# Dividing the weighted sums of a head pair, in place of the probabilities, by the softmax sums

**Profiler page.** One profiled execution on the slowest core, in us unless ns is written; L12 is line 12 of the kernel. 1 busy time (PEld: TensorE's weight loads), 2 busy tenths in 40 slices (PEclk: granted clock), 3 DMA queues, 4 the chain that ended last, 5 costly groups with the idle time before them and its releaser, 6 DMA issues.

```text
span 349.9 us, 5188 instructions; the slowest of 8 cores (343.7 to 349.9 us)
## 1 busy us (share of the span) xinstructions
PE 315.2 (90%) x1868; PEld 269.6 (77%) x1868; DVE 241.3 (69%) x337; ACT 192.5 (55%) x291; POOL 177.6 (51%) x82
## 2 busy tenths in 40 slices
PE   3976899998999699999999897887999899899991
PEld 3854799886798599988989896766888688688881
DVE  2499256656449752247577645758799999999866
ACT  4452276664861452546534435656787577777740
POOL 2246046272555469296520816935267677667600
PEclk9999699999999999999999999999999999999997
DMA  7887533012353050504410296999489999999901
GB/s 154 272 235 232 192 124 120 3 45 75 122 183 118 11 211 33 174 19 162 134 47 5 68 293 239 273 308 374 152 281 311 328 317 334 330 340 325 352 4 60
DMA packets 19678, 64.37 MB, mean 184 GB/s; under 512 B 3260, under 2 KB 3260, under 8 KB 19652
## 3 DMA queue, kind: packets, MB, share of 16 engines
q1 hardware_dynamic: 19652, 64.03, 56.4%
HBM read 63.46 MB, written 0.56 MB: 183 GB/s over the span
## 4 chain that ended last, share of the span: by engine, by line
PE 42%; DVE 21%; issue 14%; ACT 10%; DMA 6%; POOL 5%; SPq 0%; DVEq 0%; ACTq 0%; POOLq 0%
PE ps L1024 11%; PE ps L1026 11%; PE ps L1025 11%; DVE x_t L855 4%; DMA raw<-xt 3%; DMA raw_late<-w_gu 2%; ACT w_hi L650 2%; PE ps L1046 2%; PE ps L1179 2%; POOL x_t L615 2%; DVE k_parts L870 2%; ACT k_parts L664 2%; DVE probs L796 2%; DVE pt_parts L973 2%; DVE probs L804 1%
## 5 line engine op out<-in xcount | busy, mean ns | idle before, releaser
L615 POOL TENSOR_TENSOR w_lo<-raw,w_hi 128x1024 fp32r<-128x1024 f32 (+2 forms) x30 | 74.5, 2486 | 71.7 <-ACT w_hi L650 71.6
L855 DVE TENSOR_TENSOR x_t<-raw,x_t 128x1024 fp32r<-128x1024 f32 (+1 forms) x34 | 55.2, 1632 | 14.5 <-ACT x_t L650 14.5
L1024 PE MATMUL ps<-w_hi,x_t 128*128 128x256 f32 (+1 forms) x192 | 54.5, 284 | 0.5 <-DVE v_parts L892 0.5
L1026 PE MATMUL ps<-w_hi,x_t 128*128 128x256 f32 (+1 forms) x192 | 54.0, 281 | 0.0
L1025 PE MATMUL ps<-w_lo,x_t 128*128 128x256 f32 (+1 forms) x192 | 53.9, 281 | 0.0
L650 ACT ACTIVATE w_hi<-raw 128x1024 fp32r<-128x1024 f32 (+2 forms) x40 | 40.1, 1012 | 23.5 <-PE ps L1026 12.3
L1024 PE MATMUL ps<-x_t,w_hi 128*128 128x512 f32 x96 | 41.1, 429 | 9.1 <-DVE x_t L855 9.0
L650 ACT ACTIVATE x_t<-raw 128x1024 fp32r<-128x1024 f32 (+1 forms) x41 | 40.1, 993 | 13.7 <-DMA raw<-xt 8.3
L1026 PE MATMUL ps<-x_t,w_lo 128*128 128x512 f32 x96 | 39.1, 408 | 0.0
L1025 PE MATMUL ps<-x_t,w_hi 128*128 128x512 f32 x96 | 39.1, 407 | 0.0
L1024 PEld LDWEIGHTS ps<-w_hi,x_t 128*128 128x128 f32 x192 | 36.3, 189 | 0.8 <-DVE v_parts L892 0.7
(11 more groups left out here) (130 smaller groups left out, 729.2 us busy)
## 6 DMA issues: line engine op xcount, KB each, us to landing
raw<-w_gu SPq DMA_DIRECT2D x22, 512.0 KB, 8.4
raw_late<-w_gu SPq DMA_DIRECT2D x22, 512.0 KB, 8.4
raw<-w_feat SPq DMA_DIRECT2D x16, 512.0 KB, 3.6
raw<-w_down SPq DMA_DIRECT2D x14, 512.0 KB, 7.8
raw<-w_out SPq DMA_DIRECT2D x8, 512.0 KB, 4.5
raw_late<-w_down SPq DMA_DIRECT2D x8, 512.0 KB, 8.3
raw<-xt SPq DMA_DIRECT2D x5, 512.0 KB, 5.3
raw<-w_v SPq DMA_DIRECT2D x4, 512.0 KB, 3.4
```

The costliest lines, as they stand in the source:

```text
L615: pool.tensor_tensor(lo, raw, hi.bitcast(F32), ALU.subtract).then_inc(lo_pool, 1)
L855: dve.tensor_tensor(lo, raw, hi.bitcast(F32), ALU.subtract).then_inc(lo_dve, 1)
L1024: pe.matmul(dst, w[0], v[0], start=first, stop=False)
L1026: return pe.matmul(dst, w[1], v[0], start=False, stop=last)
```

**Timings so far.**

| what | value |
|---|---|
| median of 3 runs | 353.6 us (352.68 to 357.39) |
| profiled execution, slowest core, span | 349.9 us |
| other cores, span | 343.7 to 349.6 us |
| TensorE busy | 315.2 us (90%) |
| VectorE busy | 241.3 us (69%) |
| ScalarE busy | 192.5 us (55%) |
| GpSimd busy | 177.6 us (51%), x82 instructions |
| HBM | 183 GB/s over the span |

**Computes.**

```python
def forgetting_attention(q, k, v, log_f):          # the dilated heads: the same with a bias and three windows
    ...
        z = (jnp.einsum('bhqd,bhkd->bhqk', q_blk, k).astype(jnp.float32) * scale
             + (c_blk[..., :, None] - cum[..., None, :]))
        z = jnp.where(k_pos[None, :] <= q_pos[:, None], z, -jnp.inf)
        p = jax.nn.softmax(z, axis=-1)
        return jnp.einsum('bhqk,bhkd->bhqd', p.astype(v.dtype), v)
...
    mixed = jnp.concatenate([merge_heads(out_a), merge_heads(out_b), merge_heads(out_c),
                             out_d.astype(x.dtype)], axis=-1)
    return mixed @ w_out
```

**Change tried.** GpSimd no longer multiplies the probabilities by the reciprocals; the turns wait for the exponential instead. For each softmax pair a step `r` is added: two products on TensorE take the reciprocals of the two heads, each spread over 64 columns, against the identity, and give a 128x128 array that holds the reciprocal of every query on all rows of its head. VectorE copies it to `mix_den`, and in `mix` multiplies the pair's sum by it before ScalarE and VectorE split the sum. The steps for pairs 2 and 3 stand in the second and sixth quanta of kind 2 and take part in the rotation of the banks; those for pairs 4 and 5 stand between the halves of the output projection and use one fixed bank.

```diff
+                if kind == 2 and sub in (2, 6):
+                    s += [("r", 2 + sub // 4), ("evac", "r", 2 + sub // 4)]
...
+        if sub in (2, 6):
+            s += [("r", 4 + sub // 4), ("evac", "r", 4 + sub // 4)]
...
+BANK.update({("r", pr): BANK["v", 2, ST - 1] for pr in (4, 5)})
...
+        mix_den = sb(persistent, "mix_den", [P, P])
...
-                elif what == "norm":
-                    hd = a[0]
-                    p = probs[:, hd % 4, :]
-                    pool.wait_ge(rden_ready, hd - 4 + 1)
-                    pool.tensor_tensor(p, p, rden[:, hd % 4:hd % 4 + 1].broadcast_to([P, S]), ALU.mult)\
-                        .then_inc(probs_ready, 1)
...
-                    act.wait_ge(mix_summed, pr + 1)
+                    if pr < 2:
+                        act.wait_ge(mix_summed, pr + 1)
+                    else:
+                        act.wait_ge(mix_scaled, pr - 1)
...
+                    elif a[0] == "r":
+                        dve.tensor_copy(mix_den[:, :], bank[:, 0:P]).then_inc(evac_lo, 1)
...
+                    if hd >= 8:
+                        dve.wait_ge(done, DONE["r", hd // 2 - 2])
                     dve.reciprocal(rden[:, c], den[:, c]).then_inc(rden_ready, 1)
...
+                    if pr >= 2:
+                        dve.wait_ge(evac_lo, TASK["r", pr] + 1)
+                        dve.tensor_tensor(mix_sum[:, :], mix_sum[:, :], mix_den[:, :], ALU.mult)\
+                           .then_inc(mix_scaled, 1)
...
+                elif what == "r":
+
+                    pr = a[0]
+                    c = 2 * pr % 4
+                    pe.wait_ge(rden_ready, 2 * pr - 2)
+                    bank_free(st)
+                    for h in range(2):
+                        op = pe.matmul(ps[own_rows(h), BANK[st], 0:P], rden[:, c + h:c + h + 1].broadcast_to([P, HD]),
+                                       ident[:, :], start=True, stop=True)
+                    op.then_inc(done, 1)
...
-                    pe.wait_ge(probs_ready, 2 * pair + 2)
+                    if pair < 2:
+                        pe.wait_ge(probs_ready, 2 * pair + 2)
+                    else:
+                        pe.wait_ge(exp_done, 2 * pair - 2)
```

More of the change, by code:

```diff
@@ L212, in plan @@
             used = [st]
+        elif what == "r":
+            used = []
         elif what == "down":
@@ L433, in layer @@
         mix_crossed, mix_half, mix_summed = sem("mix_crossed"), sem("mix_half"), sem("mix_summed")
+        mix_scaled = sem("mix_scaled")
         own_loaded, rows_loaded = sem("own_loaded"), [sem("rows_loaded0"), sem("rows_loaded1")]
```

**Outcome.** The kernel now needs 0.73% more time.

The changed kernel takes 356.74 us in the median of 21 runs, against 354.74 us for the kernel before in 21 runs beside it. The ratio is 1.0073, with a 95% interval from 1.005 to 1.0095: slower, by about 2.6 us (0.0073 x 354.74; 1.8 to 3.4 us), and within 2%. The three runs of before that the prediction knew had a median of 353.6 us; over 21 runs it is 1.1 us higher.

A forecast was written before the change was run, and what follows sets the result against it. It took TensorE to bound the kernel where the change acts, busy 29.85 of 30 us. Costs of 0.8 + 0.35 + 0.7 less 1.3 gave +0.5 us: 354.0 us, within 351.5 and 356.5 in 8 cases of 10.

The forecast's parts named there:

- GpSimd's 15 us are no gain, except at one place: Eight GpSimd passes, 15.2 us in all, go; nearly all no gain, as TensorE waits for divisions only from 214 us.
- 1.3 us come back at that place: From 214 us, VectorE's 2.97 us split beside GpSimd's division releases a weighted sum late; 1.3 us of idle time returns.
- The products of pairs 2 and 3 cost 0.8 us: In the full TensorE stretch, the added small products of two pairs cost about 0.8 us.
- The scaling costs 0.35 us, for the last pair alone: A scaling joins the last pair's chain of sums, for which the output projection waits: 0.35 us.
- The younger bank: Two new results enter the three-bank rotation; the next key product waits behind two VectorE key passes: about 0.7 us of stalls.

**Why the prediction was wrong.**

The direction was right, slower, but the forecast was +0.5 us (354.0 against 353.6, within 351.5 to 356.5) and the measured change is +2.6 us (ratio 1.0073, interval 1.005 to 1.0095; medians of 354.74 and 356.74 us over 21 runs each). 1.1 us of the distance to 356.74 is that the three known runs of the kernel before lay low.

With 354.7 us as the time before, the same forecast would have read 355.2. So part of the distance is the luck of three runs; the misjudged terms below are not.

The main cause of the slowdown: the change puts about 2.3 us on the path in kind 2 (the stretch in which TensorE projects the keys of pairs 4 and 5, between the quanta of pairs 2 and 3), and gets back 0.4 us later. TensorE was busy 29.85 of 30 us there (145 to 175 us), and none of GpSimd's divisions runs from the first of these key copies to the scores. From ScalarE's first key copy of pair 4 to VectorE's pass over the first scores of that pair core 2 takes 37.98 us before and 40.25 after. With the change's order of PSUM banks alone, and nothing else of it, it takes 38.96; with everything but that order 39.26; with the division left out alone 37.93.

Against the forecast, kind 2 cost 2.27 us where 1.5 was charged (0.8 for products, 0.7 for banks), and the last stretch gave 0.40 where 0.95 was expected (1.3 less 0.35 for the last scaling). These two misses are 0.77 and 0.55 us.

- **GpSimd's 15 us are no gain, except at one place: right.** With the division left out alone, the stretch with the first four divisions (108.5 us from the first key copy of the kernel to that of kind 2) and kind 2 kept their lengths, and one stretch became shorter: from the scores of head 11 to the layer norm, 22.07 us in place of 23.64. There VectorE's split went from 2.97 to 1.23 us, and a wait of 1.26 us ahead of a weighted sum vanished.
- **1.3 us come back at that place: right as a mechanism (1.57 us alone), wrong in the sum.** In the changed kernel the stretch takes 23.24 us, only 0.40 less than before. The forecast charged only the products of the two pairs in the full stretch; those of pairs 4 and 5, and the scaling of pair 4, stood in the sum at nothing, beside the full gain. Nothing is right only while TensorE waits there, and the gain is the end of that wait. With the wait gone, the additions cost 1.17 us: 0.58 for pair 4's products, 0.33 for its scaling, nothing for pair 5's products and 0.26 for the last scaling. With the division kept they cost 0.19 us. This is the step that failed in its mechanism: a gain and a free ride were both taken from one wait.
- **The products of pairs 2 and 3 cost 0.8 us: too small.** They cost 1.06 us (0.54 and 0.52 by the kernel with the old order of banks). Each step shows four TensorE records for its two fp32 products.
- **The scaling costs 0.35 us, for the last pair alone: mis-sized.** It took 0.26 us at the last pair, and 0.26 us in kind 2 as well, at pair 3, where VectorE's pass over the next scores stands behind it. The latter was not in the sum.
- **The younger bank (one whose last result was written later in the order of steps) costs 0.7 us of stalls: right mechanism, too small.** It is 0.98 us: 0.38 and 0.65 us ahead of two key copies, less a few hundredths given back. The wait named, for the keys to be copied out of their bank, is the first of the two. At the second, for pair 5, the key product had begun 0.70 us after the turns already before; now it waits for the bank of the convolution's `h`, whose two VectorE instructions (0.29 us each) stand behind the keys, and begins 1.35 us after them.

The sum again with what was measured on core 2: 2.27 us in kind 2, less 0.40 in the last stretch, is +1.9 us, at the lower end of the interval. Averaged over the eight cores of the two traces it is 38.10 to 40.28, then 25.12 to 25.17 between the first scores of pair 4 and those of head 11, 23.62 to 23.41 up to the layer norm, and 105.23 to 105.77 from there to the second layer norm: +2.6 us in all. That this meets the +2.6 us of the times is partly chance, as it is one execution of each. The last 0.54 us lies in code that the change does not touch, and cores of one execution differ there by more (104.45 to 106.40). On four cores of each trace the granted clock fell to half some 5 us into that stretch, and they took 105.51 to 106.40; the others took 104.45 to 104.62, but for two cores of the changed kernel (106.03 and 106.05), where TensorE waited 3.9 and 3.8 us in all for the low part of the hidden values, against 2.6 us on the two fast ones. So it is not shown to be a price of the change.

Why the stretch between these scores gave nothing back: GpSimd's addition for head 11 waits there for a row from DRAM (the row of `rest`, 9.99 us of waiting before and 13.76 after), as in every kernel that was run; the stretch's length ranged from 22.6 to 28.1 us among cores of one kernel as much as among kernels.

**What to carry to other kernels.**

Work taken off an engine is worth the waits that end at it, not its busy time: of the 15 us taken off GpSimd 1.57 us were worth something here. And that gain must not be counted beside additions that were called free because of the same wait; do the sum with the wait closed. A result added to a rotation of banks moves the later results to a bank that was filled one place later: find for each what stands ahead of the copy that must empty this bank, or give the new result a bank that stands empty, as a score bank did here (0.99 us in kind 2, though no shorter time of the whole kernel was shown: ratios to the kernel before of 1.0036 and 1.0061, with overlapping intervals).

**What was not expected of the hardware.**

After the long wait for head 11, TensorE's granted clock fell on some cores to half (1.2 GHz), for about 3.4 us. On core 4 of the changed kernel, the slowest of its execution (stretch, length, busy us of TensorE matmul, TensorE weight load, VectorE, ScalarE, GpSimd, then granted clock, DMA share, GB/s):

```profile
217.40:220.80 3.40, 1.53 (x10) 0.97 (x8) 2.17 (x4) 1.00 (x1) 2.98 (x2) 1.00 0.39 158
220.90:224.20 3.30, 3.30 (x14) 2.51 (x15) 2.49 (x4) 3.04 (x6) 0.00 (x0) 0.51 0.67 153
224.40:227.00 2.60, 2.60 (x18) 2.29 (x17) 0.21 (x2) 0.65 (x2) 2.39 (x1) 1.00 0.79 271
```

and the instructions (start us, us):

```profile
220.75 1.08 PE L1206 MATMUL ps<-pt_parts,v_parts 128*128 128x256 f32 x4 [1.87 <-DVE pt_parts L982]
221.63 1.05 PE L1189 MATMUL ps<-ident,probs 128*128 128x128 f32 x4
```

The same four products take 0.74 us on core 2 at the full clock, and core 4's stretch up to the layer norm took 24.76 us against 23.20 to 23.25 on the others: about 1.5 us. The fall came behind TensorE being busy 1.53 of 3.40 us. The Trainium skill ("TensorE: Matmul & The Clock Gate", "What's actually happening") says that a gate sets the clock by how busy TensorE has been. The windows of core 4 agree, but core 2 was busy 1.64 of 3.40 us ahead of the same products (218.30 to 221.70) and kept the full clock.

In the kernel before, and in the one with the changed banks alone, no core fell to half in this stretch. In the two traces of the changed kernel core 4 did each time. With everything of the change but its order of banks it was two of cores 0 to 3 in one execution (24.73 and 24.78 us against 23.22 and 23.25) and three of eight cores in another; with the division left out one of cores 0 to 3 (23.65 us against 22.06 to 22.08), which lost the whole gain by it; with everything added and the division kept two of them (24.73 and 24.79 against 23.83 and 23.84). So it is not tied to an earlier arrival, nor to the division alone. Which core falls, and how often that decides the slowest core, stays open.
